# A decoder layer on eight cores: four buffers for the rows of x, an earlier pair of modulation blocks, and a bias loaded sooner

## The edit

The blocks 6 and 2 are multiplied before the first pass, and not before the third. The output rows' x gets four buffers (`xr`), two of which are new (in `xtr` and `scr`): three rows are loaded behind the last attention group, the fourth behind the last merge, and row n + 3 behind the scaling and the store of row n - 1; the up stage, whose buffers share the space, waits for the stores. The second half's mixing bias is issued behind the store of final add 11, the twelfth, and not behind add 15; the bias term then waits for add 15 and its store.

```diff
@@ -128,7 +128,7 @@
         yield ("turn", *turns.popleft()[1:])
 
 
-FIRST_BLOCKS = ((4, 0, 5, 1), (), (6, 2), (7, 3))
+FIRST_BLOCKS = ((4, 0, 5, 1, 6, 2), (), (), (7, 3))
 GROUP0 = {"a": 64, "b": 128, "up": 192, "attention": 400}
 PIECES_FROM = {**{8 + i: (GROUP0["a"] + 16 * i, 2, 12) for i in range(4)},
                **{12 + i: (GROUP0["attention"] + 48 * i + (8 if i == 0 else 4), 1, 24) for i in range(4)},
@@ -237,6 +237,7 @@
     A4 = big[:, 16384:32768].rearrange("p (n g q) -> p n g q", n=8, g=16)
     oT = big[:, 16384:32768].rearrange("p (h t) -> p h t", h=16)
     xs = [scr[:, 0:4096].bitcast(F32), scr[:, 4096:8192].bitcast(F32)]
+    xr = [xtr[:, 4096:8192].bitcast(F32), *xs, scr[:, 8192:12288].bitcast(F32)]
     xn2 = [big[:, 4096 * n:4096 * n + 2048] for n in range(NTT)]
     xs0 = [mrg[:, 4 * i:4 * i + 4, :].rearrange("p k t -> p (k t)").bitcast(F32) for i in range(4)]
     xn1 = [scr[:, 8192:10240], xtr[:, 0:2048]]
@@ -300,8 +301,8 @@
     cols_in, wm_in, bs_in, gg_out, gg1_in, pos_in = (
         dsig(n) for n in ("cols_loaded", "wm_loaded", "bs_loaded", "gate_row_stored", "gate_row_loaded", "pos_loaded"))
     x_in = [dsig("x_loaded%d" % b) for b in range(4)]
-    h1_out, h1_in, x1_out, gg2_in = (
-        [dsig("%s%d" % (n, b)) for b in range(2)] for n in ("h1_stored", "h1_loaded", "x1_stored", "gate2_loaded"))
+    h1_out, h1_in, gg2_in = ([dsig("%s%d" % (n, b)) for b in range(2)] for n in ("h1_stored", "h1_loaded", "gate2_loaded"))
+    x1_out = [dsig("x1_stored%d" % b) for b in range(4)]
     x1_in, out_st = ([dsig("%s%d" % (n, b)) for b in range(4)] for n in ("x1_loaded", "out_stored"))
     w_in = [dsig("weights%d_loaded" % i) for i in range(3)]
     keys_out, values_out, keys_in, values_in = (
@@ -976,7 +977,7 @@
                 e.wait_ge(*dve_w.at("sum", blk, n))
                 root("root", n, stat[:, 64 + 4 * n:65 + 4 * n])
                 e.wait_ge(*dve_w.at("x1", blk, n))
-                e.activation(out=xn2[n], in_=xs[n % 2], func=AF.Square, accum_out=stat[:, 96 + n:97 + n]).then_inc(*act_w.inc("x1_square", blk, n))
+                e.activation(out=xn2[n], in_=xr[n % 4], func=AF.Square, accum_out=stat[:, 96 + n:97 + n]).then_inc(*act_w.inc("x1_square", blk, n))
                 e.wait_ge(*act_w.at("x1_square", blk, n))
                 root("x1_root", n, stat[:, 96 + n:97 + n])
                 if n in (4, 5):
@@ -999,9 +1000,11 @@
                 p, (hb, yb, sgb) = i % 2, up_buffers(f)
                 if i in (2, 3):
                     turn_rows(blk, 1, i - 2)
+                if i == 0:
+                    e.wait_ge(*x1_out[0].at(blk, 4))
                 if (f, t) == (30, 0):
-                    e.wait_ge(*x1_out[0].at(blk, 6))
-                    e.wait_ge(*x1_out[1].at(blk, 7))
+                    for b in range(4):
+                        e.wait_ge(*x1_out[b].at(blk, 4 + b))
                 if i >= 2:
                     e.wait_ge(*dve_f.at("gated", blk, *cells[i - 2]))
                 for gv in range(2):
@@ -1171,6 +1174,9 @@
                         final(0, 8 * j + n)
                     if j == 3 and n == 0:
                         e.wait_ge(*bs_in.at(blk))
+                        if blk == 1:
+                            e.wait_ge(*dve_e.at("final", 0, 15))
+                            e.wait_ge(*out_st[3].at(0, 15))
                         for q4 in range(4):
                             out = psum["colsum", blk, q4]
                             e.wait_ge(*group.at("colsum", blk, q4))
@@ -1351,10 +1357,10 @@
                 e.wait_ge(*act_w.at("x1_root", blk, n))
                 e.reciprocal(out=sq, in_=sq).then_inc(*dve_w.inc("x1_rstd", blk, n))
                 e.wait_ge(*dve_w.at("x1_rstd", blk, n))
-                e.tensor_scalar(out=xn2[n], in0=xs[n % 2], scalar1=sq, scalar2=None, op0=ALU.mult).then_inc(*dve_x.inc("scaled", "second", blk, n))
+                e.tensor_scalar(out=xn2[n], in0=xr[n % 4], scalar1=sq, scalar2=None, op0=ALU.mult).then_inc(*dve_x.inc("scaled", "second", blk, n))
 
             for n in range(NTT):
-                b = n % 2
+                b = n % 4
                 part(2, n)
                 part(3, n)
                 if n >= 1:
@@ -1366,7 +1372,7 @@
                 e.reciprocal(out=rs, in_=rs).then_inc(*dve_w.inc("rstd", blk, n))
                 e.wait_ge(*dve_w.at("rstd", blk, n))
                 e.wait_ge(*x_in[b].at("out", blk, n))
-                e.scalar_tensor_tensor(out=xs[b], in0=y1[:, n, :], scalar=rs, in1=xs[b], op0=ALU.mult, op1=ALU.add).then_inc(
+                e.scalar_tensor_tensor(out=xr[b], in0=y1[:, n, :], scalar=rs, in1=xr[b], op0=ALU.mult, op1=ALU.add).then_inc(
                     *dve_w.inc("x1", blk, n))
                 if n in (4, 5):
                     turn_rows(blk, 0, n - 4)
@@ -1522,6 +1528,9 @@
             b = i % len(to)
             e.dma_start(out=to[b], in_=x_d[r0:r0 + 128, :]).then_inc(*x_in[b].inc(*site))
 
+        def mixing_bias(blk):
+            e.dma_start(out=bsb.rearrange("p g q -> p (g q)"), in_=bs_d.partition_broadcast(128)).then_inc(*bs_in.inc(blk))
+
         def gate_row(sl):
             e.wait_ge(*dve_c.at("row", sl))
             e.dma_start(out=gg_d[sl:sl + 1, :].rearrange("o (k p) -> (o k) p", p=128), in_=grow).then_inc(*gg_out.inc(sl))
@@ -1533,7 +1542,7 @@
         def x1_load(blk, k):
             nb = len(x1p[blk])
             n, b = k // 2, k % nb
-            e.wait_ge(*x1_out[n % 2].at(blk, n))
+            e.wait_ge(*x1_out[n % 4].at(blk, n))
             if k >= nb:
                 e.wait_ge(*out_st[b].at(blk, k - nb))
             e.dma_start(out=x1p[blk][b], in_=x1_rows(blk, k)).then_inc(*x1_in[b].inc(blk, k))
@@ -1554,12 +1563,11 @@
             if blk == 1:
                 for k in range(2 * NTT):
                     final(0, k)
+                    if k == 11:
+                        mixing_bias(1)
             if blk == 0:
                 e.wait_ge(*group.at("v", 0, 0, 0))
-            else:
-                e.wait_ge(*dve_e.at("final", 0, 15))
-            e.dma_start(out=bsb.rearrange("p g q -> p (g q)"), in_=bs_d.partition_broadcast(128)).then_inc(*bs_in.inc(blk))
-            if blk == 0:
+                mixing_bias(0)
                 e.wait_ge(*group.at("mix", 0, NTT - 1, 3))
                 e.wait_ge(*dve_m.at("Cg", 0, 3))
                 load_x(("ahead", 0), 0, NT, xs)
@@ -1604,15 +1612,17 @@
             e.wait_ge(*gg_out.at(0))
             e.dma_start(out=gg1b, in_=gg_d[0:1, :].partition_broadcast(128)).then_inc(*gg1_in.inc(blk))
             e.wait_ge(*group.at("attended", blk, 15, 1))
-            for n in range(2):
-                load_x(("out", blk, n), n, blk * NT + n * 128, xs)
+            for n in range(4):
+                if n == 3:
+                    e.wait_ge(*dve_b.at("merged", blk, 15, 1))
+                load_x(("out", blk, n), n, blk * NT + n * 128, xr)
             for n in range(NTT):
                 e.wait_ge(*dve_w.at("x1", blk, n))
-                e.dma_start(out=out_d[blk * NT + n * 128:blk * NT + n * 128 + 128, :], in_=xs[n % 2]).then_inc(*x1_out[n % 2].inc(blk, n))
-                if n + 2 < NTT:
-                    e.wait_ge(*dve_x.at("scaled", "second", blk, n))
-                    e.wait_ge(*x1_out[n % 2].at(blk, n))
-                    load_x(("out", blk, n + 2), n, blk * NT + n * 128 + 256, xs)
+                e.dma_start(out=out_d[blk * NT + n * 128:blk * NT + n * 128 + 128, :], in_=xr[n % 4]).then_inc(*x1_out[n % 4].inc(blk, n))
+                if 1 <= n <= 4:
+                    e.wait_ge(*dve_x.at("scaled", "second", blk, n - 1))
+                    e.wait_ge(*x1_out[(n - 1) % 4].at(blk, n - 1))
+                    load_x(("out", blk, n + 3), n + 3, blk * NT + n * 128 + 384, xr)
             if blk == 0:
                 gate_row(1)
             for oq in range(4):
@@ -1640,8 +1650,8 @@
                     x1_load(1, k)
                 for k in range(2 * NTT):
                     final(1, k)
-        for b in range(2):
-            e.wait_ge(*x1_out[b].at(1, 6 + b))
+        for b in range(4):
+            e.wait_ge(*x1_out[b].at(1, 4 + b))
         e.wait_ge(*out_st[3].at(0, 15))
         for b, k in ((1, 13), (2, 14), (0, 15)):
             e.wait_ge(*out_st[b].at(1, k))
```

## The program it belongs to

```python
mod = (silu(c) @ w_ada + b_ada).reshape(B, 6, D_MODEL)          # D_MODEL = 2048, SEQ = 2048
shift1, scale1, gate1, shift2, scale2, gate2 = ...
h = rmsnorm(x, pre_norm1_g) * (1 + scale1) + shift1
u, v, q_lat, kv_lat, k_pe, g_a, g_b = split(h @ w_in)
# mixing: v = layernorm(gelu(v)); mixed = einsum('bnpgd,gqp->bnqgd', v, w_s * mask) + b_s
y_a = gmlp_spatial_gating(gelu(u), gelu(v), gm_ln_g, gm_ln_b, gm_w_s, gm_b_s) @ w_branch_a
y_b = mla_attention(q_lat, kv_lat, k_pe, ...) @ w_branch_b      # 16 heads, causal
merged = sigmoid(g_a) * y_a + sigmoid(g_b) * y_b
x = x + gate1 * rmsnorm(merged @ w_out, post_norm1_g)           # called x1 below
h = rmsnorm(x, pre_norm2_g) * (1 + scale2) + shift2
gate_h, val_h = split(causal_dwconv(h @ w_up, conv_w, conv_b))  # D_FF = 5632
x = x + gate2 * rmsnorm((silu(gate_h) * val_h) @ w_down, post_norm2_g)
```

## The kernel as it stood

| stretch, us | what runs | length | TensorE busy | granted clock | DMA share |
|---|---|---|---|---|---|
| 0 to 121 | rows of x, first modulation blocks | 121.0 | 7.43 | 1.00 | 0.95 |
| 121 to 183.5 | first turn, four passes | 62.5 | 41.93 | 0.81 | 0.63 |
| 1242 to 1343 | output rows, first half, and the turn | 101.0 | 79.92 | 0.90 | 0.76 |
| 2350 to 2395 | end of the final adds, second half's v | 45.0 | 22.36 | 0.76 | 0.45 |
| 3467 to 3568 | output rows, second half, and the turn | 101.0 | 81.63 | 0.88 | 0.71 |

### Its profile

The page is one execution under the profiler, slowest core; times in us unless marked ns, Lnnn a source line. Parts: engine busy times, 40 slices in busy tenths (PEclk is TensorE's granted clock), DMA queues, the critical chain, the costliest instruction groups (busy, mean ns, idle before and its releaser), DMA issues.

```text
span 4470.1 us, 62482 instructions; the slowest of 8 cores (4456.4 to 4470.1 us)
## 1 busy us (share of the span) xinstructions
PE 4172.7 (93%) x22714; PEld 2028.7 (45%) x22714; DVE 1729.5 (39%) x3369; ACT 1434.4 (32%) x2656; POOL 113.3 (3%) x209
## 2 busy tenths in 40 slices
PE   0799998899989999999997999999999899999998
PEld 0344444554434444444443444566544444444444
DVE  0033436754356775520024113433212555555103
ACT  1332333430144444420042102666401444444101
POOL 0000000000000000000000000000000000000000
PEclk9899999999999999999998999999999899999999
DMA  9554754466574663334593332112233643333346
GB/s 201 103 99 92 166 116 90 100 136 113 101 188 76 113 113 76 75 70 78 118 203 92 78 78 55 37 40 69 74 78 78 182 80 78 78 78 71 72 100 169
DMA packets 55656, 448.98 MB, mean 100 GB/s; under 512 B 6176, under 2 KB 6208, under 8 KB 28352
## 3 DMA queue, kind: packets, MB, share of 16 engines
q0 software_dynamic: 25488, 328.22, 39.6%
q1 hardware_dynamic: 29872, 116.78, 8.1%
HBM read 726.99 MB, written 46.19 MB: 173 GB/s over the span
## 4 chain that ended last, share of the span: by engine, by line
PE 82%; DMA 9%; DVE 4%; issue 2%; ACT 2%; another core or an unknown queue 1%; DVEq 0%; SPq 0%; ACTq 0%; POOL 0%; POOLq 0%
PE ps L758 24%; PE ps L777 12%; PE ps L555 10%; PE ps L544 10%; PE ps L522 5%; PE ps L708 3%; PE ps L682 3%; PE ps L665 3%; PE ps L666 2%; PE ps L473 2%; DMA out<-sb_scr 2%; DMA sb_scr<-out 2%; PE ps L590 2%; PE ps L619 1%
## 5 line engine op out<-in xcount | busy, mean ns | idle before, releaser
L758 PE MATMUL ps<-sb_mrg,sb_wslot 128*128 128x512 bf16 x5632 | 1221.6, 380 | 5.5 <-DMA sb_wslot<-w_up 4.0
L758 PEld LDWEIGHTS ps<-sb_mrg,sb_wslot 128*128 128x128 bf16 x5632 | 551.6, 98 | 671.6 <-issue 12.0
L555 PE MATMUL ps<-sb_big,sb_wslot 128*128 128x512 bf16 x2048 | 464.5, 380 | 6.6 <-DVE sb_mrg L1231 6.6
L544 PE MATMUL ps<-sb_big,sb_wslot 128*128 128x512 bf16 x2048 | 462.9, 379 | 0.0
L777 PE MATMUL ps<-sb_wslot,sb_big 128*128 128x512 bf16 x2048 | 460.8, 379 | 0.0
L555 PEld LDWEIGHTS ps<-sb_big,sb_wslot 128*128 128x128 bf16 x2048 | 200.7, 98 | 249.7 <-issue 9.2
L777 PEld LDWEIGHTS ps<-sb_wslot,sb_big 128*128 128x128 bf16 x2048 | 200.4, 98 | 241.6
L544 PEld LDWEIGHTS ps<-sb_big,sb_wslot 128*128 128x128 bf16 x2048 | 200.0, 98 | 237.4
L908 ACT ACTIVATE sb_scr<-ps 128x512 f32<-128x512 f32 x128 | 76.4, 597 | 692.9 <-PE ps L544 680.0
L1410 DVE SCALAR_TENSOR_TENSOR sb_xtr<-sb_xtr,sb_cols 128x512 f32<-128x512 f32 x240 | 180.4, 752 | 261.3 <-ACT sb_xtr L1011 253.0
L949 ACT ACTIVATE sb_scr<-ps 128x512 bf16<-128x512 f32 (+3 forms) x428 | 224.1, 538 | 172.4 <-PE ps L666 79.0
(11 more groups left out here) (241 smaller groups left out, 4417.2 us busy)
## 6 DMA issues: line engine op xcount, KB each, us to landing
sb_wslot<-w_up POOLq DMA_DIRECT2D x44, 2048.0 KB, 13.5
sb_wslot<-w_ada POOLq DMA_DIRECT2D x24, 2048.0 KB, 25.9
sb_wslot<-w_down POOLq DMA_DIRECT2D x28, 1408.0 KB, 9.4
sb_wslot<-w_uv POOLq DMA_DIRECT2D x16, 2048.0 KB, 17.5
sb_wslot<-w_ag POOLq DMA_DIRECT2D x16, 2048.0 KB, 13.8
sb_wslot<-w_bg POOLq DMA_DIRECT2D x16, 2048.0 KB, 13.1
sb_scr<-x SPq DMA_DIRECT2D x24, 1024.0 KB, 7.1
sb_wslot<-w_out POOLq DMA_DIRECT2D x8, 2048.0 KB, 12.9
```

The source lines that it names most:

```text
L544: ins = e.matmul(pg, lhsT=wv[:, kc, 256 + oc * 128:256 + (oc + 1) * 128], rhs=h[:, :, kc, :], start=(kc == 0), stop=(kc == KC - 1))
L555: ins = e.matmul(py, lhsT=wv[:, g, oc * 128:(oc + 1) * 128], rhs=src, start=(g == 0), stop=(g == 15))
L758: ins = e.matmul(out, lhsT=wv[:, kc, c0:c0 + 128], rhs=mrg[:, kc, t * 512:(t + 1) * 512], start=(kc == 0), stop=(kc == KC - 1))
```

## Timing with the edit

The kernel now needs 1.2% less time.

The kernel takes 4417.05 us in the median of 4 runs (4410.44 to 4438.58), beside 4477.35 us before in the same number of runs: a ratio of 0.9876, 95% interval 0.9847 to 0.9906, so 42 to 69 us less. Ratios here leave out executions in which the cores of one die ran at a lower clock, which the medians beside them may hold. The profiled execution's slowest core is now core 3, with 4417.2 us; the mean over the eight cores fell from 4463.0 to 4406.9 us.

What follows compares the result with a forecast made beforehand. TensorE was taken to carry the chain of waits (82% of the span), so time changes only where it stands still. Terms 20 + 14 + 14 + 1 = 49 us off 4478 gave 4429 us, range 4414 to 4449.

Steps and rivals of the forecast that it cites:

- Output rows: Turn of rows 4 to 7, both halves: four buffers cut TensorE's 14.8 and 15.2 us waits to about 2; 13 to 15 us a half.
- x waited behind a store into the same buffer: Output rows: the last scaled row waited for a load of x behind such a store; the turn waits 11.9 and 11.2 us.
- First turn: Early in the kernel: reading blocks 6 and 2 earlier removes the waits for 7 and 3, restart and shortened starts, about 20 us.
- the next weights still come in time: After the first turn: the next weights are not late, since their requests move along; no loss was counted.
- Bias: End of the final adds: the mixing bias's 5.28 us load drops off, a store wait of some 4 us replaces it; 0 to 2 us.
- The other side: Strongest way to slower: earlier loads crowd the weights, bias pushes the last two x1 loads back 10 us; 4488 us, slower 0.01.

## Afterwards

### Why the prediction was right, and which of its terms were off

The medians lie 60 us apart, 4477.4 and 4417.1 us; the ratio of 0.9876 gives a saving of 1.24%, or 55 us (42 to 69). Forecast were 49 us, and the time fell inside the range of 4414 to 4449, near its lower end. The main cause is the output rows: with the four buffers alone the kernel took 4426.9 us beside 4473.7 us, ratio 0.9899, some 45 us.

The total is in part luck, since two misses offset each other: the output rows gave some 13.6 us more than forecast, and the first turn's gain did not all last. With the first turn's side effect on the accumulation banks taken away (below) the kernel took 4409.1 us in a single run, which lies under the range.

- **Output rows: right place and remedy, size too small.** Forecast were 13 to 15 us a half, because TensorE would no longer wait for the last scaled row (the row that VectorE scales and TensorE turns to columns for the up-projection). Measured, as the mean of the cores, are 21.6 and 20.0 us. The forecast took the waits of the one profiled core, 14.8 and 15.2 us; over the eight cores they were 17.4 us in each half (12.0 to 25.6), and fell to 1.5 and 1.6. The wait for the up-projection's weights fell from 4.7 and 3.4 to 1.7 and 1.5 us. The remaining 2.7 and 2.3 us are what the waits do not account for; the granted clock of the stretches, which rose from about 0.9 to 0.97 and 0.98 once the pause was gone, goes the same way, but its share was not measured by itself.
- **Why the row was late: the prediction named only half of it.** It said that x waited behind a store into the same buffer. That names the order, not the price. On the profiled core the last row's request went out at 1301.6 us, after those for two blocks of up weights at 1295.0 and 1298.5, and shared the transfer engines with them: 21.5 us to landing (20.2 to 22.4 on the eight cores). With the two blocks' requests held back until that row was there, still with two buffers and behind the same store, it landed in 6.0 us (6.0 to 7.0), and TensorE's wait for scaled rows fell from 17.4 to 2.9 and 2.3 us; but the weights then kept TensorE waiting 13.4 and 14.0 us. Three buffers, where the last load still follows a store but is requested 4.5 us ahead of the weights, did nearly as well as four (144.6 and 144.3 us for the stretches from the output projection to the end of the turn, beside 143.3). What the buffers buy is the request's place ahead of the weights. The Trainium skill states the sharing, in "DMA: Bandwidth & Descriptors", section "Issuing engines are not separate DMA queues": transfers started by different engines run on the same 16 transfer engines and interleave; the 21.5 against 6.0 us agree.
- **First turn: right at the turn, not at the end.** Forecast were 20 us from asking earlier for the modulation blocks 7 and 3. The last pass ends 20.6 us earlier, and the blocks come without a wait. But "the next weights still come in time" was only nearly so, and a second cost was not seen. Products add up in eight accumulation banks that are taken in rotation, and ScalarE empties each before it is used again. The moved blocks left this rotation two steps behind, so that the second block of v started on the bank that ScalarE empties seventh, not on the one emptied first. TensorE waited 2.55 us on every core, and on six of the eight the granted clock was 0.93 in that stretch. With the rotation moved on by two, that wait was gone, the clock was 1.00 on seven cores, and v took 99.0 and not 102.2 us (98.3 before); on two cores 1.4 and 2.0 us of waiting for v's weights came to light. Of the 20.6 us, 15 reach the output projection, and this part alone measured 0.9963, some 16.5 us. The other 1.6 us, lost between v and the output projection, are no more than the profiled executions scatter: that stretch took 897.0 us in the kernel after, 895.4 before, and 895.0 with three buffers and the same first turn. The Trainium skill's "Perfetto Trace Analysis", section "Matmuls", asks that independent groups rotate through different banks so that emptying one overlaps the next; here all eight were in the rotation, and the trace shows that its starting point matters too.
- **Bias: right.** Forecast were 0 to 2 us for loading the second half's mixing bias earlier. Alone it measured 1.0001 (0.9989 to 1.0013). The term starts 2.89 us behind the last add in place of 5.94, and waits for the last store in place of the bias, as said. Yet TensorE's wait for the term was 19.3 us as the mean of the cores, 19.0 before, and 17.1 with this part alone; whether the bias slows the last loads of x1 or the scatter hides a us or two stays open.
- **The other side.** Forecast as the way to slower was that the earlier loads crowd the weights and the bias pushes the last loads of x1 back by 10 us. Of the first there is a little: the 1.4 and 2.0 us for v's weights on two cores. The first turn also starts 1.3 us later as the mean of the cores (121.5 against 120.2 us); why was not isolated. The second would have shown in the kernel with the bias alone, which took as long as before. Both stayed small against what was gained.

### What to carry to other kernels

When a small load feeds the critical engine and a large prefetch starts at about the same time, count where its request stands in time relative to the prefetch, not only whether a buffer is free; here the third buffer already put it ahead, and the fourth added about 1 us a half. After moving work that takes banks from a rotation, check which bank the next stage starts on. Size a wait from all cores, since one core's differed from the mean by several us.

### What the runs showed that was not expected

One and the same 1 MB load of x took 20.2 to 22.4 us on the eight cores beside the weights' transfers, and 6.0 to 7.0 us with the weights held back.

One and the same pause of TensorE, 2.55 us at the start of the second block of v, came with two different clocks. On six cores the window of 163 to 187 us shows a granted clock of 0.93, a mean of the levels 2.4 and 1.2 GHz, and the 256 products behind the pause took 57.1 us; on the other two it shows 1.00, and they took 55.4 us. In the kernel with the rotation moved on, a pause of 1.39 us in the same place left the clock at 1.00 on one core, and one of 1.96 us came with 0.93 on another. The length of the pause alone does not tell which it will be.
